# The launch of a two-block kernel: the modulation weights first on the sync queue, the conditioning vectors in a tile of their own, the broadcast vectors and the distance table in pieces beside the z projections

## The edit

The three conditioning vectors get a tile of their own, `CR` of 24 rows, loaded first on the sync queue and turned by one transpose, from which ScalarE makes silu(c). The first modulation weights are issued behind them. The loads for the bias table go ahead of the third piece, the other small vectors ahead of the fourth. The turn of the small vectors and the matmuls for the bias table stand behind the transposes of `x`; their results are copied by ScalarE (`take_rows`) and no longer by VectorE. The six broadcast loads (`GBB`, `GD`, `SINK`) and the writes of `distance_table`, now six pieces, are issued on the scalar queue within the z loop. The `keep_busy` run before the column sums has six matmuls in place of seven.

```diff
@@ -47,7 +47,6 @@
 
 STAGES = [
     ("x_in", 1, 0, 8, 0, 0),
-    ("mods1", 1, 0, 0, 4, 0),
     ("norm_a", 1, 0, 0, 1, 0),
     ("ada_a", 1, 0, 0, 0, 0),
     ("kcvc", 1, 2, 2, 0, 0),
@@ -369,6 +368,7 @@
             HOT = sb("HOT", [34, 640], F32, start_up)
             RB = sb("RB", [34, 16], F32, start_up)
             US = sb("US", [16, 640], F32, start_up)
+            CR = sb("CR", [24, P], F32, start_up)
         Y = sb("Y", [P, KT, S], F32, one)
         A1H = sb("A1H", [P, KT, S], F32R, one)
         A1L = sb("A1L", [P, KT, S], F32R, one)
@@ -481,6 +481,7 @@
         hid_act, hid_turned, hid_in, cmp_k, cmp_v, cmp_raw, cmp_ln, cmp_sum, vc_in = (sem(n) for n in (
             "hid_act", "hid_turned", "hid_in", "cmp_k", "cmp_v", "cmp_raw", "cmp_ln", "cmp_sum", "vc_in"))
         dist_out = sem("dist_out")
+        launch_turned, rows_taken = sem("launch_turned"), sem("rows_taken")
         h_sq, ss_zero, ss_add = sem("h_sq"), sem("ss_zero"), sem("ss_add")
         ln_rs, ln_scale, ln_t, ln_hi, ln_lo = (sem(n) for n in ("ln_rs", "ln_scale", "ln_t", "ln_hi", "ln_lo"))
         t2_in = [sem(f"t2_in{kv}") for kv in range(2)]
@@ -626,8 +627,7 @@
             def twice(a):
                 return bass.AP(a.tensor, a.offset, [[HD, 1], [0, 2], [1, HD]])
 
-            rows = [(V_C, rows_of(ins["c"][0])), (V_C2, rows_of(ins["c_2"][0])), (V_CC, rows_of(ins["c_ctx_2"])),
-                    (V_BADA, rows_of(ins["b_ada"][0])), (V_NG, rows_of(ins["norm_gain"][0])),
+            rows = [(V_BADA, rows_of(ins["b_ada"][0])), (V_NG, rows_of(ins["norm_gain"][0])),
                     (V_N1, ins["norm1_2"].rearrange("l (r c) -> (l r) c", c=P)),
                     (V_N2, ins["norm2_2"].rearrange("l (r c) -> (l r) c", c=P)),
                     (V_CONV, ins["sc_conv_w_2"][0].rearrange("j (r c) -> (j r) c", c=P)),
@@ -657,14 +657,18 @@
         @block.sync
         def _(sp):
             sp.dma_start(CN[:, :], consts[:, 0:C_KEEP]).then_inc(const_in, 16)
-            sp.wait_ge(vec_zero, 1)
-            rows_in(sp, 0)
-            sp.dma_start(HOT[:, :], consts[0:34, C_HOT:C_HOT + 640]).then_inc(row_in, 16)
-            sp.dma_start(RB[0:32, :], ins["rel_bias"]).then_inc(row_in, 16)
-            sp.dma_start(RB[32:34, :], consts[32:34, C_HEAD:C_HEAD + 16]).then_inc(row_in, 16)
+            for j, src in enumerate((ins["c"][0], ins["c_2"][0], ins["c_ctx_2"])):
+                sp.dma_start(CR[8 * j:8 * j + 8, :], src.rearrange("(r c) -> r c", c=P)).then_inc(const_in, 16)
 
             w_ada = ins["w_ada"][0].rearrange("(k p) n -> k p n", p=P)
             for k in range(KT):
+                if k == 2:
+                    sp.dma_start(HOT[:, :], consts[0:34, C_HOT:C_HOT + 640]).then_inc(row_in, 16)
+                    sp.dma_start(RB[0:32, :], ins["rel_bias"]).then_inc(row_in, 16)
+                    sp.dma_start(RB[32:34, :], consts[32:34, C_HEAD:C_HEAD + 16]).then_inc(row_in, 16)
+                if k == 3:
+                    sp.wait_ge(vec_zero, 1)
+                    rows_in(sp, 0)
                 sp.dma_start(AB[:, k, :], w_ada[k, :, 0:2 * D]).then_inc(ada_loaded[k], 16)
 
             def panel(a, j, src, kts=8, cols=P):
@@ -936,16 +940,8 @@
                    start=True, stop=True).then_inc(small_done, 1)
 
             pe.wait_ge(const_in, 16)
-            a = At("mods1")
-            pe.wait_ge(vec_in, 16 * len(small_rows()))
-            for k in range(2):
-                take_small(a, k)
-                tp(PS[:, SMALL, 0:P], VEC[:, k, :], IDENT).then_inc(small_done, 1)
-            pe.wait_ge(row_in, 48)
-            for k in range(2):
-                take_small(a, 2 + k)
-                mm(PS[0:16, SMALL, 0:320], RB[:, :], HOT[:, k * 320:(k + 1) * 320], start=True, stop=True)\
-                    .then_inc(small_done, 1)
+            pe.wait_ge(const_in, 16 * 4)
+            tp(PS[:, 3, 0:24], CR[:, :], IDENT[0:24, 0:24]).then_inc(launch_turned, 1)
             pe.wait_ge(x_in, 16)
             sums = At("norm_a")
             take_small(sums, 0)
@@ -960,7 +956,15 @@
                 if f:
                     add_square(f - 1)
             add_square(KT - 1)
-            keep_busy(7, 6)
+            pe.wait_ge(vec_in, 16 * len(small_rows()))
+            for k in range(2):
+                tp(PS[:, 2, k * P:(k + 1) * P], VEC[:, k, :], IDENT)
+            pe.wait_ge(row_in, 48)
+            pe.wait_ge(cs_ready, 1)
+            mm(PS[0:16, 2, 2 * P:4 * P], RB[:, :], HOT[:, 0:2 * P], start=True, stop=True)
+            mm(PS[0:16, 3, 0:3 * P], RB[:, :], HOT[:, 2 * P:5 * P], start=True, stop=True).then_inc(launch_turned, 1)
+            pe.wait_ge(ada_used, 9)
+            keep_busy(6, 6)
             for half in range(2):
                 pe.wait_ge(ada_used, 2 * KT - 2 + half)
                 m = column_sums(PS[:, 4 + half, :], AA[:, half, :])
@@ -1559,35 +1563,37 @@
                 if 0 in tiles:
                     root(At(stage), 0, RS[:, 0, 0:n], 1.0 / D, ln_rs, n)
                 if first_panels is not None:
-                    send_distances()
+                    take_rows()
                     for j in range(2):
                         split(first_panels, j)
                 for k in tiles:
                     act.wait_ge(ln_t, 8 * L + k + 1)
                     f(dst[:, k, tok], RAW[:, k % 2, 0:n], ACT.Identity, bias=bias[:, k:k + 1]).then_inc(ln_hi, 1)
 
-            def send_distances():
-
-                act.wait_ge(rows_out, 16)
-                for head, at, n in ((0, 3 * P - 1, 2 * P), (8, P - 1, S)):
-                    act.dma_start(dist_table[head:head + 8, :, 0:n],
-                                  bass.AP(dist_rows.tensor, head * 640 + at, [[640, 8], [-1, P], [1, n]]))\
-                        .then_inc(dist_out, 16)
+            def take_rows():
+
+                act.wait_ge(launch_turned, 2)
+                f(VT[:, :], PS[:, 2, 0:2 * P], ACT.Copy).then_inc(rows_taken, 1)
+                f(US[:, 0:2 * P], PS[0:16, 2, 2 * P:4 * P], ACT.Copy).then_inc(rows_taken, 1)
+                f(US[:, 2 * P:5 * P], PS[0:16, 3, 0:3 * P], ACT.Copy).then_inc(rows_taken, 1)
+                act.wait_ge(rows_taken, 3)
+                act.dma_start(dist_rows, US[:, :]).then_inc(rows_out, 16)
+
+            def send_distances(q):
+
+                if q == 0:
+                    act.wait_ge(rows_out, 16)
+                head, heads, at, n = (4 * q, 4, 3 * P - 1, 2 * P) if q < 2 else (4 + 2 * q, 2, P - 1, S)
+                act.dma_start(dist_table[head:head + heads, :, 0:n],
+                              bass.AP(dist_rows.tensor, head * 640 + at, [[640, heads], [-1, P], [1, n]]))\
+                    .then_inc(dist_out, 16)
 
             act.dma_start(XS[:, :, :], ins["x"][0].rearrange("(t p) d -> p t d", p=P)).then_inc(x_in, 16)
             act.wait_ge(vec_zero, 1)
             rows_in(act, 1)
 
-            act.dma_start(GBB[:, :], ins["b_nsa_gate"].rearrange("o n -> (o n)").partition_broadcast(P)).then_inc(extra_in, 16)
-            for which, name in enumerate(("diff_q_norm_2", "diff_k_norm_2")):
-                for half in range(2):
-                    src, dst = ins[name][0], GD[:, which, 32 * half:32 * half + 32]
-                    act.dma_start(view(dst, [16, 2], [1, 16]),
-                                  bass.AP(src.tensor, src.offset + 16 * half, [[0, P], [32, 2], [1, 16]])).then_inc(extra_in, 16)
-            act.dma_start(SINK[:, :], ins["sinks"].rearrange("o n -> (o n)").partition_broadcast(P)).then_inc(extra_in, 16)
-            a = At("mods1")
-            act.wait_ge(small_free, a.small(0) + 1)
-            f(CS[:, :], VT[:, V_C:V_C + 24], ACT.Silu).then_inc(cs_ready, 1)
+            act.wait_ge(launch_turned, 1)
+            f(CS[:, :], PS[:, 3, 0:24], ACT.Silu).then_inc(cs_ready, 1)
 
             a = At("x_in")
             act.wait_ge(eps_set, 1)
@@ -1598,10 +1604,6 @@
                     act.wait_ge(ss_add, k - 1)
                 f(SQ[:, k % 2, :], PS[:, b, :], ACT.Square).then_inc(h_sq, 1)
                 f(H[:, k, :], PS[:, b, :], ACT.Copy).then_inc(acc_free[b], 1)
-            a = At("mods1")
-            act.wait_ge(small_free, a.small(3) + 1)
-            act.dma_start(dist_rows, US[:, :]).then_inc(rows_out, 16)
-
             load_set(LN_AND_EXP)
             layer_norm("norm_a", 0, A1H, slice(0, S), M1, first_panels=At("kcvc"))
 
@@ -1633,10 +1635,26 @@
                     act.dma_start(T2[0:HD, kv, g, :], KCR[h, kv, :]).then_inc(t2_in[kv], 16)
                     act.dma_start(T2[HD:P, kv, g, 0:S - 1], KCR[h, kv, 1:S]).then_inc(t2_in[kv], 16)
             load_set(SILU)
+            def gains_in(q):
+
+                if q in (0, 1):
+                    src, dst = ((ins["b_nsa_gate"], GBB), (ins["sinks"], SINK))[q]
+                    act.dma_start(dst[:, :], src.rearrange("o n -> (o n)").partition_broadcast(P)).then_inc(extra_in, 16)
+                    return
+                which, half = divmod(q - 2, 2)
```

(31 more changed lines are left out.)

## The computation

```python
def hybrid_layer(x, c, w_ada, b_ada, norm_gain, w_in, ...):
    mod = silu(c) @ w_ada + b_ada              # shift, scale, gate: 3 x 1024
    shift, scale, gate = split(mod, 3)
    h = rms_norm(x, norm_gain) * (1 + scale) + shift
    parts = h @ w_in                           # z gates, compressed keys and values, q, k, v ...
    ...                                        # windowed and block-sparse attention, with a bias
                                               # by distance from rel_bias, sinks, gates, w_out
# the second block: differential attention, short convolution, two SwiGLU networks
# its own modulations come from c_2 and c_ctx_2 with ada_w_2
```

## Baseline

| what | before |
|---|---|
| median of 3 runs, us | 1718.24 |
| profiled execution, its own time, us | 1718.99 |
| its span, us | 1717.2 |
| busy share: TensorE, VectorE, ScalarE, GpSimd | 97%, 57%, 40%, 4% |
| TensorE busy in the first of 40 slices of the span, tenths | 6 |
| granted clock, us 50 to 60, and 60 to 70 | 1.00, 0.83 |
| DMA share and rate, us 10 to 20 | 0.62, 237 GB/s |
| DMA share and rate, us 20 to 30 | 1.03, 419 GB/s |
| DMA share and rate, us 40 to 50 | 0.71, 219 GB/s |
| queue q10 from us 40 to 60 | 2.76 MB, 36.8% of the 16 engines |
| scalar queue: the two issues into `distance_table` | at 35.23, 3.58 us together |
| scalar queue: the two pairs of `GD` issues at the launch | 0.97 and 3.74 us |

### Its profile

The page is one execution under the profiler, slowest core; times in us unless marked ns, Lnnn a source line. Parts: engine busy times, 40 slices in busy tenths (PEclk is TensorE's granted clock), DMA queues, the critical chain, the costliest instruction groups (busy, mean ns, idle before and its releaser), DMA issues.

```text
span 1717.2 us, 22981 instructions
## 1 busy us (share of the span) xinstructions
PE 1671.4 (97%) x8926; PEld 1383.1 (81%) x8926; DVE 976.0 (57%) x1806; ACT 678.5 (40%) x1413; POOL 61.8 (4%) x120
## 2 busy tenths in 40 slices
PE   6999999999999999999999999999999999999998
PEld 3677777788999999777888888887888788888887
DVE  5667567857677667766555554336565633333332
ACT  3434556654355545644232323223222422333221
POOL 0000000000000000000000000000000000000000
PEclk9999999999999999999999999999999999999999
DMA  8886333303213222223666665443433233333332
GB/s 309 228 249 188 92 98 112 87 19 86 62 50 111 50 86 73 64 62 90 187 190 190 176 176 143 118 117 86 135 110 103 81 98 98 98 95 95 96 114 80
DMA packets 290215, 202.02 MB, mean 118 GB/s; under 512 B 76247, under 2 KB 272072, under 8 KB 289082
## 3 DMA queue, kind: packets, MB, share of 16 engines
q1 hardware_dynamic: 266942, 133.21, 27.9%
q0 software_dynamic: 15536, 56.37, 10.9%
q10 hardware_dynamic: 7628, 10.97, 1.9%
HBM read 197.33 MB, written 5.28 MB: 118 GB/s over the span
## 4 chain that ended last, share of the span: by engine, by line
PE 86%; DVE 7%; DMA 3%; ACT 2%; issue 2%; SPq 1%; DVEq 0%; ACTq 0%
PE PS L869 13%; PE PS L871 13%; PE PS L870 13%; PE PS L851 5%; PE PS L852 5%; PE PS L853 5%; PE PS L1293 3%; PE PS L1295 3%; PE PS L1294 3%; PE PS L1343 3%; PE PS L1102 2%; PE PS L1367 2%; PE PS L1076 1%; PE PS L1355 1%; PE PS L903 1%
## 5 line engine op out<-in xcount | busy, mean ns | idle before, releaser
L2032 DVE TENSOR_TENSOR WL<-WS,WH 128x512 fp32r<-128x512 f32 x416 | 268.3, 687 | 247.1 <-ACT WH L1520 246.8
L1520 ACT ACTIVATE WH<-WS 128x512 fp32r<-128x512 f32 x416 | 237.9, 621 | 179.8 <-PE PS L853 135.0
L869 PE MATMUL PS<-A3H,WL 128*128 128x512 f32 x672 | 262.8, 391 | 0.1
L871 PE MATMUL PS<-A3H,WH 128*128 128x512 f32 x672 | 261.6, 389 | 0.0
L870 PE MATMUL PS<-A3L,WH 128*128 128x512 f32 x672 | 261.4, 389 | 0.0
L869 PEld LDWEIGHTS PS<-A3H,WL 128*128 128x128 f32 x672 | 126.1, 188 | 30.3 <-issue 4.5
L871 PEld LDWEIGHTS PS<-A3H,WH 128*128 128x128 f32 x672 | 126.1, 188 | 26.3
L870 PEld LDWEIGHTS PS<-A3L,WH 128*128 128x128 f32 x672 | 126.2, 188 | 25.8
L851 PE MATMUL PS<-GH,WL 128*128 128x512 f32 x352 | 137.4, 390 | 0.6 <-DVE WL L2032 0.6
L853 PE MATMUL PS<-GH,WH 128*128 128x512 f32 x352 | 137.0, 389 | 0.0
L852 PE MATMUL PS<-GL,WH 128*128 128x512 f32 x352 | 137.0, 389 | 0.0
(11 more groups left out here) (361 smaller groups left out, 3422.9 us busy)
## 6 DMA issues: line engine op xcount, KB each, us to landing
AW<-in_ada_w POOLq DMA_DIRECT2D x96, 512.0 KB, 4.2
WS<-in_ffn_w_gate_up SPq DMA_DIRECT2D x88, 512.0 KB, 4.5
WS<-in_ffn_w_down SPq DMA_DIRECT2D x32, 512.0 KB, 4.2
WS<-in_sc_w_in SPq DMA_DIRECT2D x24, 512.0 KB, 4.0
AB<-in_w_ada SPq DMA_DIRECT2D x8, 1024.0 KB, 15.8
WS<-in_w_in SPq DMA_DIRECT2D x32, 256.0 KB, 4.9
WS<-in_diff_w_qkv SPq DMA_DIRECT2D x64, 128.0 KB, 2.6
WS<-in_ffn_w_down SPq DMA_DIRECT2D x16, 384.0 KB, 3.5
```

What stands on the lines that cost most here:

```text
L869: mm(PS[:, b, :], wl[:, k, :], hi[:, k, 0:S], start=(k == 0), stop=False)
L871: m = mm(PS[:, b, :], wh[:, k, :], hi[:, k, 0:S], start=False, stop=(k == KT - 1))
L1520: f(weights(p)[0][:, k, :], WS[:, p % 2, k, :], ACT.Copy).then_inc(w_hi, 1)
L2032: tt(lo[:, k, :], WS[:, p % 2, k, :], hi[:, k, :].bitcast(F32), ALU.subtract).then_inc(w_lo, 1)
```

## On the chip

Change in run time: +2.2%.

The changed kernel takes 1757.4 us, the median of five runs (1756.75 to 1758.04), beside 1718.9 us for the kernel before, the median of five runs too: a ratio of 1.0222, with a 95% interval of 1.021 to 1.0233. It is slower by 38.5 us. Its profiled span is 1755.3 us. The time lies far outside the forecast range, on the other side.

What follows compares the result with a forecast made beforehand. TensorE was taken as 97% busy, so the launch pays only where it idles or is held up; 13 us won less 3 us lost gives a net 10 us, hence 1708 us, range 1702.5 to 1714.5.

Steps and rivals of the forecast that it cites:

- some 10 us of all 16 engines: z stage: about 3 MB of distance table now lands there, where the DMA engines are already nearly full.
- 3 us of lost time: z stage and behind: panels and hidden weights arrive later beside the moved table and twelve more ScalarE issues; costs 3 us.
- 13 us won: Launch to early z: 8 us from earlier kcvc, the 3.34 us z wait, about 1.8 us from the clock.
- strongest way to the other side: z stage: table pieces and broadcasts block the scalar queue, panels come 2 us late, clock drops; 16 us lost, 1721 us.
- VectorE can start to add up the modulation products some 8 us earlier: Launch: first weights issued at about 2.5 us instead of 8.4, so VectorE's 20 us of adding must start earlier.
- the first projections (kcvc) start 8 us earlier: Launch: kcvc panels near 33 us instead of 40.7, its matmuls near 37.5 instead of 45.5; worth 8 us.
- the z panel would land before kcvc is done: Start of z: with the table out of the way, the 3.34 us TensorE wait is given back, about 1.8 us more.

## Review

### Why the prediction was wrong

**The main cause.** The distance table was cut into six pieces by heads, two of four heads and four of two heads, and a piece with two heads is written by only two of the 16 DMA engines. The changed kernel takes 1757.4 us and the kernel before 1718.9. With the same six pieces at the same places, of the same bytes, cut by queries so that each has all eight heads, it takes 1727.0 us: 30.4 of the 38.5 us hang on the cut. The pieces by heads alone, put into the kernel before, make it 1757.8 us. With whole writes of eight heads, and the broadcast loads too back where they had been, the changed kernel takes 1718.3 us.

**How the cut costs time.** In the changed kernel the table's queue kept 1.7 engines busy from 120 to 130 us, in the z stage (10.8% of 16), where whole writes of eight heads had kept 7.1 busy (44.5% of 16). It moved 0.42 MB in these 10 us, the whole writes 1.73 MB in 10 us: some 24 GB/s for each busy engine in both. An estimate from that: two engines move 49 GB/s, a piece of 512 KB takes them 10.7 us, and the four pieces of two heads take them 43 us, in a stage that is 68.5 us long in the kernel before. Weight loads that are in flight meanwhile hardly move: from 116 to 122 us, within a load that took 15.0 us, the queue of the weights moved 0.08 MB and kept 0.6 engines busy (3.8% of 16). The reading that fits is that each load has a share on the two full engines and lands only with that share. So single loads of 512 KB of hidden-layer weights took 19.1 (5.8 of it the issue), 15.0, 10.4 and 10.5 us on the chain, where the first two on that of the kernel before took 9.9 and 5.6 us, and for long stretches all but some two engines were idle. TensorE waited 35.7 us in five gaps in front of the hidden-layer matmuls.

The z stage became 46.5 us longer (115.0 beside 68.5 us). TensorE stood still in it for 36.5 us more (37.8 beside 1.3 us), and was busy 10.0 us longer with the same matmuls (77.2 beside 67.2 us). The second part goes with its granted clock, which was 1.00 from 80 to 160 us in the kernel before and, behind the gaps, 0.73 to 0.79 in the windows of 20 us of that stretch: a mean between its two levels, 2.4 and 1.2 GHz. In the first 400 us of the kernel before it was below 1.00 only behind the 3.3 us gap ahead of z (0.83 from 60 to 70 us).

That pieces two by two used the same two engines is not seen directly, since the trace does not name the engine of a packet. It is borne out by this: two pieces were issued at 81.3 and 88.2 us, and from 90 to 100 us the table's queue still had only 9.8% of 16 engines, or 1.6, and moved 0.38 MB, less than one piece.

The Trainium skill, "DMA: Bandwidth & Descriptors", section "Why a DMA increments its semaphore by 16 and not by 1", states the rule: the slowest dimension (of a size above 1) of each access pattern sets how many engines share a DMA, the largest number up to 16 that divides both sizes, and on the hardware queues these are the lowest-numbered ones. The trace agrees for the count (7.1 engines busy with 8 heads, 1.7 with 2); which engines they were no run here shows. The same page, in "Rules for kernel authors", says in effect that an outer dimension of size c keeps the whole DMA to at most c engines, which is the fault of this change.

**The step that failed.** The prediction counted the moved table as some 10 us of all 16 engines, and took 3 us of lost time for it and the broadcast loads, against 13 us won. What it did not ask is over how many engines each piece is spread; a share of busy time over 16 engines hides that two of them are full. In the place of these 3 us the z stage became 46.5 us longer. With the pieces cut by queries, and so without this fault, it is still 16.2 us longer than in the kernel before (84.7 beside 68.5 us), so the term was too small for the bytes and the broadcasts as well. Of that the table takes 7.8 us (77.0 beside 69.2, with the broadcasts at the launch in both) and the broadcasts 7.7 us (84.7 beside 77.0). In the kernel's time they cost less, 5.0 us (1723.3 beside 1718.3) and 3.7 us (1727.0 beside 1723.3), since with each of them gone from the launch z begins earlier (the stage lengths are from one profiled execution each and can be a microsecond or two off).

Its strongest way to the other side was a stalled scalar queue, worth 1721 us. Such stalls are there (two issues of `GD` took 4.9 and 5.9 us), but moving the broadcasts back to the launch leaves the changed kernel at 1756.3 us: they are not the main cause. Without that cause the broadcasts in z do cost: 3.7 us with the pieces cut by queries, 5.4 us with the table ahead of the panels (1723.8 beside 1718.3).

**What was right, and how much of it.** The prediction said that VectorE can start to add up the modulation products some 8 us earlier, and that the first projections (kcvc) start 8 us earlier for it. The first product was made at 11.04 us instead of 18.83, but VectorE then waited 5.8 us for later pieces and kcvc started at 41.58 us instead of 45.52: 3.9 us, half of the term. The new order of the loads alone did not bring even these: with the table and the broadcasts where they had been, kcvc started at 45.47 us and the kernel took 1718.3 us, a ratio of 1.0000 (0.9991 to 1.0009). Two things held it there. The DMA share was 0.99 from 10 to 20 us and 1.01 from 20 to 30 us, so the pieces came one by one, VectorE waited 8.2 us for them, and the last add ended only 1.5 us earlier than in the kernel before (38.37 beside 39.88 us). And ScalarE was held by the table, whose rows it waits for and whose two writes it issues, and came to the kcvc panels at 39.49 us. With the table out of the way and the broadcasts at the launch in both, the new order starts kcvc 1.8 us earlier (44.06 beside 45.87 us); taking the broadcasts away from the launch gives another 2.5 us (41.58 beside 44.06).

The prediction further said that the z panel would land before kcvc is done once the table is out of the way. That was so: TensorE has no wait ahead of z in the changed kernel, nor with the pieces alone put into the kernel before. z began at 53.30 us instead of 60.48 in the first, and at 57.60 us in the second. These 7.2 us of a forecast 13 are real, and the 46.5 us come behind them.

**What stays open.** Whether the well-cut table can be had beside z for nothing, say over 16 engines or farther behind, was not tried. The 5.0 us it costs were not split into waits for panels and for hidden weights. That a load is held by its share on the two full engines is read from the busy shares; no view here shows single engines. How much of the late loads is the wait for their issue on the sync queue, 5.8 us for one of them, was not separated either.

### What to carry to other kernels

When a transfer is cut into pieces to run beside others, look at the outermost dimension of each piece and leave it whole: cut along an inner dimension. Here eight heads outermost in place of two, with the same bytes at the same places, gave back 30.4 us. A DMA share that falls while TensorE waits, with a rate that stands still at a small constant (49 GB/s here), is a sign that a few engines are full and that other transfers end with theirs. Issuing loads earlier, in a stretch where the DMA engines are full already, gains little, even when the chain shows the issues at its head: look at what else comes last there, here the scalar queue with the table. And count what is moved out of one stage as a cost in the stage that takes it, apart from the earlier start that it gives.

### What the runs showed of the hardware

- A DRAM-to-DRAM write in rows of 2 KB moved some 24 GB/s for each busy engine, both with two heads outermost (0.42 MB in 10 us on 1.7 engines) and with eight (1.73 MB in 10 us on 7.1).
- The issue of a small load can hold the scalar queue for long: two `GD` issues of 16 KB took 4.9 and 5.9 us in the changed kernel, and 0.9 us a pair with the table cut by queries. The sync queue was held too: the issue of one 512 KB load took 5.8 us.
- Two costs were not additive: taking the broadcasts back to the launch was worth 1.1 us, within the noise, beside the pieces by heads, and 3.7 us without them.
